# Attention pipeline of a hybrid encoder: the value products moved behind the dense products of the same turn, and outputs evicted ahead of the exponentials

**Profiler page.** The page is one execution under the profiler, slowest core; times in us unless marked ns, Lnnn a source line. Parts: engine busy times, 40 slices in busy tenths (PEclk is TensorE's granted clock), DMA queues, the critical chain, the costliest instruction groups (busy, mean ns, idle before and its releaser), DMA issues.

```text
span 1267.0 us, 19985 instructions
## 1 busy us (share of the span) xinstructions
PE 1153.2 (91%) x8083; PEld 1023.6 (81%) x8083; DVE 623.3 (49%) x907; ACT 396.0 (31%) x654; POOL 227.0 (18%) x212
## 2 busy tenths in 40 slices
PE   5256558999999999999999999999999999999997
PEld 4245447999999999999999967668888888888886
DVE  5989993445433334334444435545443343334443
ACT  5311112333322223223333345644322222223332
POOL 3788880000111211210000000000111211110000
PEclk9977778999999999999999989989999999999999
DMA  7213333223232233223223312103332223322232
GB/s 120 78 34 60 71 72 87 72 96 100 67 99 89 77 99 99 70 79 93 91 91 107 102 50 68 34 1 100 100 100 88 82 95 99 99 71 92 91 91 87
DMA packets 119513, 104.59 MB, mean 83 GB/s; under 512 B 21996, under 2 KB 117344, under 8 KB 119136
## 3 DMA queue, kind: packets, MB, share of 16 engines
q1 hardware_dynamic: 109096, 99.58, 26.3%
q10 hardware_dynamic: 10368, 4.33, 1.6%
HBM read 98.11 MB, written 5.24 MB: 82 GB/s over the span
## 4 chain that ended last, share of the span: by engine, by line
issue 43%; PE 39%; DVE 11%; POOL 3%; DMA 2%; SPq 1%; ACTq 0%; ACT 0%; POOLq 0%; DVEq 0%
PE banks L1216 37%; POOL gate L518 2%; DVE zs L1001 1%; DMA raw_c_im<-in_ssm_c_im 1%; DVE zt L1004 1%; DVE z L999 1%; DVE inj L959 1%; DVE inj_t L957 1%; DVE inj L958 1%; DVE inj_t L960 1%; PE banks L1303 0%; ACTq L610 0%; DMA y_dram<-y_act 0%; DMA y_feat<-y_dram 0%; SPq L351 0%
## 5 line engine op out<-in xcount | busy, mean ns | idle before, releaser
L540 ACT CAST w_high<-raw 128x1024 fp32r<-128x1024 f32 x188 | 197.3, 1050 | 594.9 <-PE banks L1216 594.8
L798 DVE TENSOR_TENSOR w_low<-raw,w_high 128x1024 fp32r<-128x1024 f32 x188 | 230.8, 1228 | 210.1 <-ACT w_high L540 210.0
L1216 PE MATMUL banks<-x_high,w_high 128*128 128x264 f32 (+1 forms) x1184 | 323.5, 326 | 1.0 <-DVE x_low L1031 1.0
L1216 PE MATMUL banks<-x_low,w_high 128*128 128x264 f32 (+1 forms) x1184 | 321.7, 325 | 0.0
L1216 PE MATMUL banks<-x_high,w_low 128*128 128x264 f32 (+1 forms) x1184 | 320.6, 323 | 0.0
L1216 PEld LDWEIGHTS banks<-x_high,w_high 128*128 128x128 f32 x1184 | 197.7, 189 | 21.7 <-issue 2.2
L1216 PEld LDWEIGHTS banks<-x_high,w_low 128*128 128x128 f32 x1184 | 198.8, 190 | 18.4
L1216 PEld LDWEIGHTS banks<-x_low,w_high 128*128 128x128 f32 x1184 | 198.3, 189 | 18.2
L518 POOL TENSOR_TENSOR gate<-gate,rstd_row 128x528 f32<-128x528 f32 (+1 forms) x44 | 79.3, 1802 | 396.8 <-ACT gate L678 396.8
L1216 PE MATMUL banks<-a_high,w_low 128*128 128x264 f32 (+1 forms) x528 | 140.9, 321 | 0.0
L1216 PE MATMUL banks<-a_low,w_high 128*128 128x264 f32 (+1 forms) x528 | 140.8, 321 | 0.0
(11 more groups left out here) (271 smaller groups left out, 1338.5 us busy)
## 6 DMA issues: line engine op xcount, KB each, us to landing
raw<-in_ffn_w_gate SPq DMA_DIRECT2D x22, 1024.0 KB, 5.3
raw<-in_ffn_w_up SPq DMA_DIRECT2D x22, 1024.0 KB, 5.3
raw<-in_ffn_w_down SPq DMA_DIRECT2D x16, 768.0 KB, 4.7
raw<-in_ffn_w_down SPq DMA_DIRECT2D x16, 640.0 KB, 4.4
raw<-in_attn_w_qkv SPq DMA_DIRECT2D x6, 1024.0 KB, 5.1
raw<-in_ssm_w_glu_b SPq DMA_DIRECT2D x4, 1024.0 KB, 5.2
raw<-in_ssm_w_glu_a SPq DMA_DIRECT2D x4, 1024.0 KB, 5.2
k_toep<-k_dram SPq DMA_DIRECT2D x64, 64.0 KB, 3.0
```

Of the source, the lines that this page charges most:

```text
L540: nc.scalar.copy(w_high[:, j], raw[:, slot, :, j * P:(j + 1) * P]).then_inc(w_rounded, 1)
L798: nc.vector.tensor_tensor(w_low[:, j], raw[:, slot, :, j * P:(j + 1) * P], w_high[:, j], ALU.subtract).then_inc(w_split, 1)
L1216: ins = nc.tensor.matmul(banks[:, bank + h, 0:cn], w[:, j, k, :], xx[:, first_k + k, c0 + base:c0 + base + cn], start=start and k == 0 and ...
```

**Timings so far.**

| what | value |
|---|---|
| median of the runs | 1266.7 us |
| profiled execution, its own time | 1268.77 us |
| its span in the profile | 1267.0 us |
| TensorE busy | 1153.2 us, 91% of the span |
| VectorE, ScalarE busy | 623.3 us (49%), 396.0 us (31%) |
| loop of attention steps | about 742 to 846 us of the span |
| TensorE busy from 760 to 780 us and from 780 to 800 us | 20.00 us each |
| TensorE busy from 820 to 830, 830 to 840 and 840 to 850 us | 10.00, 9.33 and 7.70 us |

**Task.**

```python
s_meta = jnp.einsum('bcqkgd,bmkd->bckgqm', q_r, k_m) * scale
s_band = jnp.einsum('bcqkgd,bcskd->bckgqs', q_r, k_band) * scale
s_band = jnp.where(band_valid[None, :, None, None, None, :], s_band, NEG_INF)
p = jax.nn.softmax(jnp.concatenate([s_meta, s_band, sink_r], axis=-1), axis=-1)
p_meta, p_band = p[..., :N_META], p[..., N_META:-1]
out_r = (jnp.einsum('bckgqm,bmkd->bcqkgd', p_meta, v_m)
         + jnp.einsum('bckgqs,bcskd->bcqkgd', p_band, v_band))
out = jnp.concatenate([out_m, out_r], axis=1)
return out @ w_o + b_o
```

**Change tried.** The loop runs 17 turns in place of 18. In TensorE's list the value products of step s-1, not s-2, stand in turn s, and behind the dense products. In ScalarE's list the high part of the output of step s-2 is taken ahead of the exponentials of step s, no longer behind them. In VectorE's list its low part is taken between the softmax shift and the normalisation of step s. The output of the last step is taken behind the loop. No instruction is added, removed or changed in size.

```diff
 # ScalarE
-            for s in range(STEPS + 2):
-                if 1 <= s < STEPS + 1:
+            for s in range(STEPS + 1):
+                if s >= 1:
                     prob_transposed(s - 1)
+                if s >= 2:
+                    out_high(s - 2)
                 if s < STEPS:
                     exponentials(s)
-                if s >= 2:
-                    out_high(s - 2)
                 if s % 2 and s < QUERY_STEPS:
...
+            out_high(STEPS - 1)
 # VectorE
-            for s in range(STEPS + 2):
+            for s in range(STEPS + 1):
                 if s < STEPS:
                     softmax_shift(s)
-                    normalize(s)
                 if s >= 2:
                     out_low(s - 2)
+                if s < STEPS:
+                    normalize(s)
...
+            out_low(STEPS - 1)
 # TensorE
-            for s in range(STEPS + 2):
+            for s in range(STEPS + 1):
                 if s < STEPS:
                     scores(s)
-                if 1 <= s < STEPS + 1:
+                if s >= 1:
                     transpose_probs(s - 1)
-                if s >= 2:
-                    values(s - 2)
                 if s < QUERY_STEPS:
                     query_block(FIRST_QUERIES + s // 2, s % 2)
                 if s in WO_STEPS:
...
                     product(QUAD_WO, m, 0, 2, o_high, o_low, m, SEQ, start=k0 == 0, stop=False, w_k=k0, used=False)
+                if s >= 1:
+                    values(s - 1)
             pe.wait_ge(o_split, STEPS)
```

**Effect.** About level: a run takes 0.33% more time than it did.

The change made the kernel slower: 1270.28 us (median of 12 runs, 1267.55 to 1271.27) against 1266.16 us of the kernel before measured side by side (12 runs, 1262.79 to 1268.94). The ratio is 1.0033, with a 95% interval of 1.0022 to 1.0044. The prediction was 1266.8 us, with 1264.8 to 1268.3 us as its range.

The account below looks back on a forecast made before the run. The prediction took TensorE to bound the kernel. It summed +0.9 us (projection turns) and -0.1 to -0.6 us to about +0.4 us, no measurable change, and forecast 1266.8 us, range 1264.8 to 1268.3 us.

Parts of the forecast that it names:

- the drain: Behind the loop: 0.4 us given back by an earlier last value product, less 0.3 us by which the last exponentials slipped.
- the query turns only permute work: In the query turns TensorE is busy without a break, so moving value products within a turn saves or costs nothing.
- the wait in the projection turns: TensorE waits some 0.15 us for the output bank in each of six projection turns, together 0.9 us.
- fills a wait in the turn before: One value product leaves the drain but only fills a wait in the turn before; no size of its own.
- The named way to the other side: Higher clock through the last value product and first projection tile: about 2.5 us more saved, near 1264.0 us.

**Why the prediction was wrong.**

**The main cause.** The change puts the value products of step s-1 at the end of turn s. They write the one PSUM bank that holds the attention output, so they wait until the output of step s-2 has been taken from it by ScalarE (high part) and then VectorE (low part). The change takes this output behind the copies of the transposed probabilities, in the same turn. So in a projection turn the value products start 0.25 us after TensorE could have gone on from its dense piece of 1.59 us, and in the drain the last one starts 0.8 us later than the copies alone would allow. With the output taken first in each turn, and nothing else altered, the kernel took 1266.70 us against 1267.15 of the kernel before, ratio 0.9998 (0.9988 to 1.0008), where the change had measured 1.0033 (1.0022 to 1.0044). In its trace the stretch from the first scores to the third projection tile took 109.44 us, where the kernel before took 109.61 and the changed one 111.48. So the measured loss hangs on when the output is taken, and not on the place of the value products; how much of it the traces account for is said below.

**Right: the query turns only permute work.** The prediction said that TensorE is busy there without a break. From the transposes of turn 2 to those of turn 10 the kernel before took 809.42 - 757.95 = 51.47 us and the changed one 810.15 - 758.66 = 51.49. Their dense pieces are long enough to hide the eviction.

**Right in mechanism, too small in size: the wait in the projection turns.** The prediction put it at 0.15 us a turn, 0.9 us in all, and called the sum too small to measure. It measured 0.25 us. The eviction started where the prediction had it, 828.23 - 827.36 = 0.87 us behind the start of the dense piece. But from there to the value products 829.20 - 828.23 = 0.97 us passed, where the prediction's estimate for both parts and the hand-over came to 0.87 us. The six turns grew by 1.38 us (32.31 against 30.93). Without the waits they took 30.76 us, so the waits themselves are 1.54 us; the kernel before has in these turns two of the longer value products (steps 8 and 12, 1.31 us where others take 1.16) and the changed one only one.

**Wrong: the drain.** This is the step that failed. The prediction said that the drain gives 0.1 to 0.6 us back: the last value product waits less, and the value product that leaves the drain costs nothing, because it "fills a wait in the turn before". It held the last turn at its old place in time. But one value product more now stands in turn 1, where TensorE has no wait that it could fill: it takes 1.31 us there, and the transposes of turn 10 come 1.34 us later behind the first scores. The last transposes follow the scores and exponentials of their own turn, these slip along, and the wait ahead of the transposes stayed at 1.02 us to the hundredth, so nothing was filled. The same shows in a kernel that leaves turn 10 without a value product: the turn took 5.25 us, with a wait of 1.18 us for the probabilities, where the kernel before took 5.33 with the product.

The drain itself got only 0.85 us shorter, although a whole value product left it, because the last one waits 1.77 us, at first for the copies and then for the output of the step before. And 0.43 of the 0.85 us came with the clock: from the second half of the last value product to the projection the kernel before took 846.35 - 844.33 = 2.02 us, with a granted clock of 0.50 from 844.4 us on, and the changed one 847.61 - 846.02 = 1.59 us, with 1.00 up to 847.2 us. The net is 1.34 - 0.85 = 0.49 us lost instead of some 0.3 us won. ScalarE could have taken that output earlier: the product that makes it ended at 840.78 + 0.66 = 841.44 in the trace, before the last transposes began, and ScalarE took it at 844.47. With only this one eviction moved ahead of the copy, the drain took 4.33 us instead of 5.15.

The forecast also lies below its own sum: +0.9 less 0.1 to 0.6 is +0.3 to +0.8 us, so 1267.0 to 1267.5 us on its base, not 1266.8; and only the 0.1 is worked out (0.4 less 0.3), not the 0.6.

The page "PSUM — Partial Sum Buffer" of the Trainium skill, in "PSUM bank collisions raise a hardware error", says that two engines must not touch one bank in the same quadrant at the same time, even in different columns. By that, the free half of the output bank can't be used to write one output while the one before is read. No run here shows it, and a second half was not tried.

The page "Perfetto Trace Analysis" of the Trainium skill, in "Optimization Strategy", advises to find the gap on the engine that bounds the stretch, the semaphore that ends it, and a way to let what it waits for start sooner. The six waits named the low part of the output, and letting it start sooner removed them: with the output taken first in each turn the six turns took 30.77 us instead of 32.31.

**The named way to the other side** was a higher clock through the drain, worth 2.5 us by its estimate. The changed kernel did keep it through the last value product (0.66 us for the eight products of its second half, where 1.10 stand in the kernel before), and that is the 0.43 us above. It won nothing at the projection: the third tile started 5.38 us after the first in both kernels, since its weights are rounded and split only after the first tile has freed their place, and TensorE waited 0.96 us for them.

**What stays open.** The two traces of the changed kernel hold 1.87 and 0.87 us of loss from the first scores to the third tile. They differ by the clock at the first transposes; both traces of the kernel before had the lower one, as the trace with 1.87 us, so that is the like-for-like figure. The times hold 4.1 and 3.1 us in two comparisons, whose intervals reach down to 0.22% (2.8 us) and 0.15% (1.9 us). So about half of the measured loss is in no trace. That it goes when the output is taken first was measured; where it arises was not. The part behind the third tile is equal to 0.1 us. The part ahead of attention is the same code in all kernels, yet the first scores came anywhere from 738.28 to 744.02 us in eight traces of them, so the times of single traced executions can't be set against medians to a microsecond or two. Both traces of the kernel before were of executions (1268.77 and 1268.83 us) some 2 us above its medians. Whether its quicker executions also have a shorter loop was not seen.

**What to carry to other kernels.**

When a product is moved later in a turn, its wait for the buffer moves with it: ask when the buffer's last reader runs, and put that reader where its engine is idle, ahead of work that comes in the same turn. Moving work from a drain into the loop pays only if it fills a wait whose end doesn't move along: a wait that follows a chain started in the same turn slips with the turn. Cut both traces at the same instructions before adding up differences, and keep the spread ahead of the stretch out of the sum.

**What was not expected of the hardware.**

The granted clock differed between executions of one and the same program at the same instructions: the first transposes of the changed kernel, behind the same wait of 3.06 us, took 1.06 us in one trace and 0.63 in the other (granted clock 0.50 and 1.00), and the stretch up to turn 10 took 68.64 and 67.64 us. With the output taken first in the projection turns alone, a saving of 1.54 us in these turns came with a clock that fell ahead of the last value products, and 0.93 us of it was gone again (drain 6.08 us instead of 5.15). Near places where TensorE waits for one to three microseconds, as it did here for 1.8 and 3.1, a single trace thus says to about 1 us what a reordering is worth, not to a tenth.
